# Rope tables packed into partition blocks, and merge-phase weights staged in device memory

**Profile.** The page is one execution under the profiler, slowest core; times in us unless marked ns, Lnnn a source line. Parts: engine busy times, 40 slices in busy tenths (PEclk is TensorE's granted clock), DMA queues, the critical chain, the costliest instruction groups (busy, mean ns, idle before and its releaser), DMA issues.

```text
span 3677.1 us, 42526 instructions; the slowest of 8 cores (3667.2 to 3677.1 us)
## 1 busy us (share of the span) xinstructions
PE 2703.0 (74%) x12278; PEld 1139.2 (31%) x12512; DVE 1769.3 (48%) x2161; ACT 1658.2 (45%) x2248; POOL 802.2 (22%) x419
## 2 busy tenths in 40 slices
PE   1046539999999999916677778568878787786976
PEld 0022213333333333303333333223333243332422
DVE  6445544455545544436666666333333434334342
ACT  1112208999999999902323233223233232332322
POOL 0000011100000000087676761202122121211212
PEclk9567759999999999958888888879999798998988
DMA  3312125500000000010000000153333233423322
GB/s 66 74 31 63 41 23 53 49 1 1 1 1 1 1 1 1 1 15 4 3 4 4 4 1 1 35 120 115 100 133 95 100 111 100 130 89 112 110 94 89
DMA packets 153694, 181.76 MB, mean 49 GB/s; under 512 B 88448, under 2 KB 91392, under 8 KB 153472
## 3 DMA queue, kind: packets, MB, share of 16 engines
q1 hardware_dynamic: 88224, 140.86, 12.5%
q0 software_dynamic: 65248, 38.18, 6.8%
HBM read 183.63 MB, written 27.26 MB: 57 GB/s over the span
## 4 chain that ended last, share of the span: by engine, by line
PE 60%; DVE 15%; issue 9%; DMA 8%; POOL 4%; ACT 2%; DVEq 0%; SPq 0%; POOLq 0%; ACTq 0%
PE psp L542 12%; PE psp L522 11%; PE psp L1041 8%; PE psp L981 4%; PE psp L1048 4%; DMA out<-ot 4%; PE psp L375 4%; PE psp L842 3%; DVE mt L1017 2%; PE psp L858 2%; POOL ot L1088 2%; PE psp L845 2%; PE psp L844 2%; PE psp L863 2%; PE psp L861 2%
## 5 line engine op out<-in xcount | busy, mean ns | idle before, releaser
L537 ACT ACTIVATE PTp<-psp 128x1024 bf16<-128x1024 f32 x1024 | 951.2, 1087 | 59.5 <-PE psp L522 59.3
L522 PE MATMUL psp<-QT,KT 96*128 96x512 bf16 x2048 | 614.2, 381 | 3.2 <-DVE QT L496 3.2
L542 PE MATMUL psp<-PTp,VA 128*128 128x512 bf16 x1965 | 593.0, 379 | 12.0 <-DVE VA L212 4.5
L210 ACT CAST S<-psp 128x512 bf16<-128x512 f32 x320 | 185.6, 586 | 458.6 <-PE psp L823 334.6
L1041 PE MATMUL psp<-c_hT,wg 128*128 128x512 bf16 x1504 | 359.8, 379 | 8.5 <-ACT gt L1044 6.9
L981 PE MATMUL psp<-c_hT,wz 128*128 128x512 bf16 x1003 | 270.3, 428 | 88.7 <-DVE c_hT L330 42.9
L556 DVE RECIPROCAL rinv<-psp 64x512 f32<-64x512 f32 x64 | 214.7, 3355 | 187.1 <-PE psp L542 183.4
L1044 ACT ACTIVATE gt<-psp,bg 128x512 bf16<-128x512 f32 x192 | 131.2, 687 | 312.5 <-PE psp L1041 312.3
L522 PEld LDWEIGHTS psp<-QT,KT 96*128 96x128 bf16 x2048 | 192.6, 97 | 244.3 <-issue 21.0
L542 PEld LDWEIGHTS psp<-PTp,VA 128*128 128x128 bf16 x2048 | 166.5, 97 | 308.2 <-issue 210.0
L212 DVE CAST S<-psp 128x512 bf16<-128x512 f32 x320 | 219.3, 690 | 82.8 <-PE psp L823 32.0
(11 more groups left out here) (237 smaller groups left out, 3606.3 us busy)
## 6 DMA issues: line engine op xcount, KB each, us to landing
wg<-wsc SPq DMA_DIRECT2D x192, 256.0 KB, 2.7
wz<-wsc SPq DMA_DIRECT2D x64, 512.0 KB, 3.8
xt<-x SPq DMA_DIRECT2D x32, 512.0 KB, 3.9
c_xt<-x SPq DMA_DIRECT2D x32, 512.0 KB, 5.3
xr<-x SPq DMA_DIRECT2D x32, 512.0 KB, 4.0
out<-ot POOLq DMA_DIRECT2D x32, 512.0 KB, 5.8
wsc<-w_in POOLq DMA_DIRECT2D x40, 256.0 KB, 4.3
wbr<-w_br POOLq DMA_DIRECT2D x3, 1024.0 KB, 13.6
```

Source lines behind the costliest of these rows:

```text
L210: op("act", R, W, lambda e: e.copy(out=out_ap, in_=in_ap))
L522: i_ = e.matmul(PS[2 * j + i][:, :], lhsT=Kt[0:96, kt * 128:(kt + 1) * 128], rhs=Qt[0:96, :], start=True, stop=True)
L537: op("act", ["PS%d" % (2 * j), "PS%d" % (2 * j + 1)], [ptn], lambda e: e.activation(out=pt[:], in_=PSP[j][:, :], func=AF.Exp, scale=scale))
L542: i_ = e.matmul(pv[:, :], lhsT=Va[:, kt, :], rhs=pt[:, i * 512:(i + 1) * 512], start=(kt == 0), stop=(kt == NT - 1))
```

**Timings so far.**

| what | value |
|---|---|
| time before, median of 2 runs | 3686.52 us (3685.07 to 3687.96) |
| the profiled execution, its time | 3678.43 us |
| its span, slowest core | 3677.1 us |
| PE busy | 2703.0 us (74%) |
| DVE busy | 1769.3 us (48%) |
| ACT busy | 1658.2 us (45%) |
| POOL busy | 802.2 us (22%) |
| load of one branch weight, 1 MB in bf16, issue to landing | 13.6 us (median of 3) |
| copy of one 256 KB weight block to scratch | 4.3 us (median of 40) |

**Task.**

```python
cos, sin = rope_tables(positions)
h = rms_norm(x, pre_norm[l])
proj = jnp.einsum('bld,dc->blc', h, w_in[l])
u_ssm, z_ssm, c_q, c_kv, k_rope, z_mla, q_mem, z_mem, gate_logits = split_columns(proj)
...
merged = (gates[:, :, 0] * ((jax.nn.silu(z_ssm) * y_ssm) @ w_branch_ssm[l])
          + gates[:, :, 1] * ((jax.nn.silu(z_mla) * y_mla) @ w_branch_mla[l])
          + gates[:, :, 2] * ((jax.nn.silu(z_mem) * y_mem) @ w_branch_mem[l]))
out = merged @ w_out[l]
x = x + rms_norm(out, post_norm[l])
```

**Change tried.** The position row is loaded as four blocks of 1024 into four groups of 32 partitions; the tables are built in one pass at a quarter of their former length, and the products read the partition group that belongs to their 512 positions. In phase M four more copies convert the branch and output weights into scratch tensors. In phase C SyncE's queue loads these, in place of the GpSimd queue's converting loads.

```diff
+    wbsc = nc.dram_tensor("wbsc", [3, 128, 4, D], BF16, kind="Internal").ap()
+    wosc = nc.dram_tensor("wosc", [128, 8, D], BF16, kind="Internal").ap()
...
-        cosT = kb.sb(esA, "cosT", [128, L], F32)
-        sinT = kb.sb(esA, "sinT", [128, L], F32)
+        cosT = kb.sb(esA, "cosT", [128, L // 4], F32)
+        sinT = kb.sb(esA, "sinT", [128, L // 4], F32)
+
+        def rope_tab(tab, c):
+            blk = c // 2
+            return tab[32 * blk:32 * blk + 32, (c % 2) * 512:(c % 2) * 512 + 512]
...
-            RC = 1024
+            RC = L // 4
...
-            for rc in range(L // RC):
-                rs_ = slice(rc * RC, (rc + 1) * RC)
-                dma("sp", [], ["pos_i"], pos_i[:], pos[:, rs_].partition_broadcast(128))
-                op("dve", ["pos_i"], ["ang"], lambda e: e.tensor_copy(out=ang[:], in_=pos_i[:]))
...
+            for blk in range(4):
+                dma("sp", [], ["pos_i"], pos_i[32 * blk:32 * blk + 32, :], pos[:, blk * RC:(blk + 1) * RC].partition_broadcast(32))
+            op("dve", ["pos_i"], ["ang"], lambda e: e.tensor_copy(out=ang[:], in_=pos_i[:]))
...
-                    op("dve", [pkan, "cosT"], ["tm1"], lambda e: e.tensor_tensor(out=tm1[64:96, :], in0=pka[64:96, :], in1=cosT[64:96, cs], op=ALU.mult))
+                    op("dve", [pkan, "cosT"], ["tm1"], lambda e: e.tensor_tensor(out=tm1[64:96, :], in0=pka[64:96, :], in1=rope_tab(cosT, c), op=ALU.mult))
...
+                for b_ in range(3):
+                    dma("pool", [], ["wbsc"], wbsc[b_], w_br[b_].rearrange("(k p) c -> p k c", p=128))
+                dma("pool", [], ["wosc"], wosc, w_out.rearrange("(k p) c -> p k c", p=128))
...
         for b in range(3):
-            dma("pool", [], ["wbr"], wbr[:, b], w_br[b].rearrange("(k p) c -> p k c", p=128))
-        dma("pool", [], ["wo"], wo[:], w_out.rearrange("(k p) c -> p k c", p=128))
+            dma("sp", ["wbsc"], ["wbr"], wbr[:, b], wbsc[b])
+        dma("sp", ["wosc"], ["wo"], wo[:], wosc)
```

More of the change, by code:

```diff
@@ new lines, in build @@
+            for blk in range(4):
+                dma("sp", [], ["pos_i"], pos_i[32 * blk:32 * blk + 32, :], pos[:, blk * RC:(blk + 1) * RC].partition_broadcast(32))
+            op("dve", ["pos_i"], ["ang"], lambda e: e.tensor_copy(out=ang[:], in_=pos_i[:]))
+            op("dve", ["ang", "ccols"], ["ang"], lambda e: e.tensor_scalar(out=ang[:], in0=ang[:], scalar1=ccols[:, 0:1], scalar2=None, op0=ALU.mult))
+            for which, tab, tn, scale_ap in (("sin", sinT, "sinT", ccols[:, 1:2]), ("cos", cosT, "cosT", 1.0)):
+                if which == "cos":
+                    op("dve", ["ang"], ["ang"], lambda e: e.tensor_scalar(out=ang[:], in0=ang[:], scalar1=math.pi / 2, scalar2=None, op0=ALU.add))
+                op("dve", ["ang"], ["t1"], lambda e: e.tensor_scalar(out=t1[:], in0=ang[:], scalar1=1.0 / TWO_PI, scalar2=None, op0=ALU.mult))
+                op("dve", ["t1"], ["ki"], lambda e: e.tensor_copy(out=ki[:], in_=t1[:]))
+                op("dve", ["ki"], ["t1"], lambda e: e.tensor_copy(out=t1[:], in_=ki[:]))
+                op("dve", ["t1", "ang"], [tn], lambda e: e.scalar_tensor_tensor(out=tab[:], in0=t1[:], scalar=-C1, in1=ang[:], op0=ALU.mult, op1=ALU.add))
+                op("dve", ["t1", tn], [tn], lambda e: e.scalar_tensor_tensor(out=tab[:], in0=t1[:], scalar=-C2, in1=tab[:], op0=ALU.mult, op1=ALU.add))
+                op("dve", [tn], [tn], lambda e: e.tensor_scalar(out=tab[:], in0=tab[:], scalar1=-math.pi, scalar2=math.pi, op0=ALU.max, op1=ALU.min))
+                op("act", [tn, "ccols"], [tn], lambda e: e.activation(out=tab[:], in_=tab[:], func=AF.Sin, scale=scale_ap))
@@ L409, in build @@
                     op("dve", [pkvn, "rkv", "gkv"], ["ckvnT%d" % c], lambda e: e.scalar_tensor_tensor(out=ckvnT[:, cs], in0=pkv[:, :], scalar=gkv[:, 0:1], in1=rkv[:], op0=ALU.mult, op1=ALU.mult))
-                    op("dve", [pkan, "cosT"], ["tm1"], lambda e: e.tensor_tensor(out=tm1[64:96, :], in0=pka[64:96, :], in1=cosT[64:96, cs], op=ALU.mult))
-                    op("dve", [pkbn, "sinT"], ["tm2"], lambda e: e.tensor_tensor(out=tm2[64:96, :], in0=pkb[64:96, :], in1=sinT[64:96, cs], op=ALU.mult))
+                    op("dve", [pkan, "cosT"], ["tm1"], lambda e: e.tensor_tensor(out=tm1[64:96, :], in0=pka[64:96, :], in1=rope_tab(cosT, c), op=ALU.mult))
+                    op("dve", [pkbn, "sinT"], ["tm2"], lambda e: e.tensor_tensor(out=tm2[64:96, :], in0=pkb[64:96, :], in1=rope_tab(sinT, c), op=ALU.mult))
                     op("dve", ["tm1", "tm2"], ["krT%d" % c], lambda e: e.tensor_tensor(out=krT[64:96, cs], in0=tm1[64:96, :], in1=tm2[64:96, :], op=ALU.add))
@@ L493, in gen_q @@
                     copy_op("dve", [qan], [Qn], Qt[0:64, :], qa[0:64, :])
-                    op("dve", [qan, "cosT"], ["tq1"], lambda e: e.tensor_tensor(out=tq1[64:96, :], in0=qa[64:96, :], in1=cosT[64:96, qs], op=ALU.mult))
-                    op("dve", [qan, "sinT"], ["tq2"], lambda e: e.tensor_tensor(out=tq2[64:96, :], in0=qa[96:128, :], in1=sinT[64:96, qs], op=ALU.mult))
+                    op("dve", [qan, "cosT"], ["tq1"], lambda e: e.tensor_tensor(out=tq1[64:96, :], in0=qa[64:96, :], in1=rope_tab(cosT, qg), op=ALU.mult))
+                    op("dve", [qan, "sinT"], ["tq2"], lambda e: e.tensor_tensor(out=tq2[64:96, :], in0=qa[96:128, :], in1=rope_tab(sinT, qg), op=ALU.mult))
                     op("dve", ["tq1", "tq2"], [Qn], lambda e: e.tensor_tensor(out=Qt[64:96, :], in0=tq1[64:96, :], in1=tq2[64:96, :], op=ALU.add))
@@ L903, in phase_c @@
     PS, PSB, uT, ymlaT, kmemT, vmem, ones_b, ident_b = (G[k] for k in ("PS", "PSB", "uT", "ymlaT", "kmemT", "vmem", "ones_b", "ident_b"))
-    w_br, w_out, b_gate, post_norm, x, out, wsc = (G[k] for k in ("w_br", "w_out", "b_gate", "post_norm", "x", "out", "wsc"))
+    w_br, w_out, b_gate, post_norm, x, out, wsc, wbsc, wosc = (G[k] for k in ("w_br", "w_out", "b_gate", "post_norm", "x", "out", "wsc", "wbsc", "wosc"))
     hT_norm, hT_tr, dump, copy_op, evac_eng = G["hT_norm"], G["hT_tr"], G["dump"], G["copy_op"], G["evac_eng"]
```

**Effect.** The edit saved 0.76% of the run time.

The changed kernel takes 3658.49 us (median of 11 runs, beside 3684.67 us for 10 runs of the kernel before). Compared run with run the ratio is 0.9924, with a 95% interval of 0.9912 to 0.9935: 28 us faster, between 24 and 32 us. The profiled execution took 3658.16 us. These two medians are over all runs; every other comparison in this study leaves out the runs in which one half of the chip was granted a lower clock (the medians are then 3654.35 us of six runs and 3683.28 us of eight), and where that happened in a profiled execution only the cores of the other half are read.

The account below looks back on a forecast made before the run. VectorE's table building was taken to bound the start, and waits for inputs and weights crowded by converting loads the merge phase's start. Gains of 39 + 4 = 43 us gave 3644 us, range 3624 to 3665 us.

Parts of the forecast that it names:

- The 42 us: Program start: one VectorE table pass of 14.0 us remains of four, so 42 us leave the path.
- The position loads, forecast to end 3 us later: Program start: four small position loads follow one another at some 2 us each, ending about 3 us later than one.
- the memory weights would be no limit: Program start: memory-key weights land 20.8 us after issue, before TensorE asks for them at 34 us or so.
- The staged weights, forecast to gain 4 us: Start of the merge phase: 5 MB read instead of 10 MB, ahead of the inputs; net gain 4 us.
- the first input tile 12 us later: Start of the merge phase: first input tile estimated 12 us later, with weights on the same queue ahead of the inputs.
- nearly unhindered: Start of the merge phase: second input pair and weights nearly unhindered, where the chain waited 7.1 and 7.8 us.
- the conversion costs nothing in the attention phase: Weight conversion moves into the attention phase, where ScalarE sets the pace and DMA engines idle; no cost counted.
- The strongest way to the other side: Inputs wait behind all 5 MB, 25 us more; position loads 6 us each, 18 us more; about 3 us left, 3684 us.

**Why the prediction was right in its direction and missed a third of the gain.**

**What the time came from.** The main cause of the measured gain of 28 us (24 to 32 us) is the packed tables: with them alone, and the weight loads of phase C as before, the ratio to the time before was 0.9925, against 0.9924 for the whole change. At the start of the program VectorE builds the rotary tables ahead of everything else, 14.0 us for each pass over 1024 elements per partition. Four passes became one, which takes 42 us off the path. Of these 14 us were given back at once: the first table operation started at 23.6 us instead of 9.4 us (medians of the eight cores). The rest, 28 us, is how much earlier the first matmul of the memory keys started, 50.2 us instead of 78.0 us. That this equals the whole gain is partly chance: later stretches won some 7 us more, and the staged weights lost some 6 us.

**The 42 us** were forecast from four passes of 14.0 us, of which one stays, and came out so: VectorE built the tables for 56.2 us before and for 14.1 us after.

**The position loads, forecast to end 3 us later "at some 2 us each", ended 14 us later.** This term was mis-sized by 11 us, the most of all. With the 10 us by which the staged weights missed (below) and the 7 us or so that later stretches won unforeseen, it makes the way from the forecast gain of 43 us to the measured 28 us: 43 - 11 - 10 + 7 = 29. That the forecast missed by no more than 15 us is thus partly luck. The change splits one load of 512 KB into four of 128 KB that write one tile name, so each waits for the one before. The forecast took some 2 us for each. The chain of waits shows 4.59, 8.14, 5.69 and 3.70 us, beside the 2 MB load of the memory weights. Both halves were tested. With the four freed from one another, the first table operation started at 13.7 us, though each load took 9.2 us. With the memory weights held back and the loads still in a row, it started at 14.1 us, and three of the four loads took 2.5 to 2.7 us. Either way the kernel took about 3646 us, some 8 us below the changed kernel's 3654 us, so it takes both to make the cost: waits in a row, and each about doubled by a bulk load. The Trainium skill, in "DMA: Bandwidth & Descriptors", section "Issuing engines are not separate DMA queues", says that transfers started from different engines run on the same 16 DMA engines and interleave. The trace agrees: the position loads go out on SyncE's queue and the weights on GpSimd's, and the former took 5.1 us (median) beside the latter, against 2.7 us with the latter held back.

**That the memory weights would be no limit**, as they land before TensorE asks for them, held: they landed 19.8 us after issue, and their first matmul came at 50 us.

**The staged weights, forecast to gain 4 us, lose about 6 us.** Alone, with the old tables, they made the kernel slower by 1.5 to 10 us (ratio 1.0016). In the profiled executions the first projection of phase C then comes 52.8 us after the end of the scan instead of 39.7 us, and the first gate product 106.6 us instead of 99.3 us. The forecast had the first input tile 12 us later, which is about what happened (it was first used 34.0 us after the end of the scan's last copy on the slowest core, against 22.6 us on the slowest core before). What failed is the second half of that step, that the second pair of inputs and the first weights would come "nearly unhindered" and more than make this up. The wait for the second pair did go (7.1 us before), but on the slowest core TensorE still waited 3.7 and 3.7 us for projection weights, where it had waited 7.8 us. Of the nearly 12 us by which the first projection came later in the changed kernel only about 6 us were won back by the first gate product. The cause is the order in one queue. The 5 MB of staged weights are issued ahead of the inputs, two of the three branch loads wait 13 us in all for the one before, and a 512 KB issue behind the weights then holds the queue for 10 us. With the same loads moved behind the inputs, the first projection came 33.6 us after the scan instead of 51.3 us, and the kernel's ratio fell to 0.9899. With only the waits among the three loads taken away it came at 47.6 us, and the 512 KB issue held the queue for 15.3 us instead. Before the change these weights came through GpSimd's queue, and none of them stood in front of the inputs on SyncE's. That the conversion costs nothing in the attention phase held: with the staged weights alone the scan ended at 2365.1 us, against 2366.0 us before.

**What stays open.** The parts do not add up to the microsecond. By what the staged weights lose, the packed tables alone should be some 6 us faster than the whole change. The first gate product does come earlier with them alone, 100.8 us after the scan instead of 105.3 us, yet the two kernels take the same time; their intervals leave room for 8 us either way. The 7 us of later stretches are two that came out shorter in the profiled execution of the changed kernel: from the memory keys to the first projection of phase A it took 111.1 us instead of 114.6 us (the kernels of the other runs lie between 111.7 and 114.2 us, with no order that the edits explain), and the tail of the scan took 4 us less, told of below. From the first gate product to the last residual addition the medians of the profiled executions differ by 6 us (1202 to 1208 us) without any edit there. Sending the staged weights over a third queue was not tried.

**The strongest way to the other side** named both terms that went wrong: position loads of 6 us each (18 us; 14 us were measured) and inputs behind all 5 MB (25 us; 12 us at the first projection, 6 us at the first gate). It had the mechanisms; its sizes were too large. Its sum does not quite hold either: 42 - 18 - 25 gives -1 us, and the 3 us that it leaves need the forecast gain of 4 us counted beside its opposite.

**What to carry to other kernels.**

Splitting one transfer into pieces that write one tile name turned one latency into four in a row here, and the latency to count with was the one beside the bulk load that ran then: 22 us in all, where 12 us did with the bulk load held back, and also with a name for each piece. Moving a load to another queue changes what stands behind it: halving the bytes read for the weights of phase C did not help the inputs that now queued behind them. Before a transfer is made cheaper, look in the timeline of its new queue for what will be issued after it and when that is needed.

**What the runs showed of the hardware.**

One 512 KB issue on SyncE's queue (the post-norm gain) held the queue for 10.3 us with loads of 1 MB and 2 MB issued just ahead of it, and for 15.3 us with 5 MB ahead of it. With only a 12 KB load ahead of it, it took 2.7 us, and 5.2 us in the kernel before, where GpSimd's queue was loading and converting the weights at the time. So the time to issue one transfer was no fixed cost here: it grew with what was under way.

A stretch that no edit touches changed by 4 us with the granted clock of TensorE. From the last matmul at line 844 (852 after the change), which belongs to the scan's last forward pass, to the first matmul after the scan it took 110.2 or 110.3 us on 6 of 8 cores before and on 6 of 8 with the staged weights alone, and 105.9 to 106.1 us on all eight cores of the changed kernel and of every other run with the packed tables. The windows show three stretches of 35 us from that matmul on, of core 6 before and then of core 0 after; after the stretch come its length and the busy time with (x count) of PE, PEld, DVE, ACT and POOL, then the granted clock, the DMA share and GB/s.

```profile
2215.80:2250.80 35.00, 23.77 (x112) 11.08 (x112) 17.23 (x23) 0.81 (x2) 8.21 (x5) 0.89 0.00 0
2250.80:2285.80 35.00, 31.20 (x168) 13.27 (x171) 23.66 (x34) 15.63 (x27) 0.00 (x0) 0.77 0.00 1
2285.80:2320.80 35.00, 30.78 (x145) 13.57 (x146) 17.34 (x21) 9.47 (x17) 0.00 (x0) 1.00 0.00 1
```

```profile
2190.90:2225.90 35.00, 23.75 (x112) 11.06 (x112) 17.24 (x22) 0.93 (x2) 8.01 (x5) 0.89 0.00 0
2225.90:2260.90 35.00, 31.43 (x188) 14.24 (x192) 27.44 (x39) 18.84 (x33) 0.00 (x0) 0.92 0.00 1
2260.90:2295.90 35.00, 26.55 (x124) 11.64 (x124) 13.66 (x16) 8.71 (x16) 0.00 (x0) 0.96 0.00 1
```

In the first stretch TensorE does the same work at the same mean clock, 0.89. In the second the mean is 0.77 before, a mix of the two levels of 1.2 and 2.4 GHz with more time at the lower one, and 0.92 after, and 20 matmuls fewer are done before. The two other cores of the kernel before, with the same instructions, were granted 0.91 in that stretch and took 106.2 us, so the time goes with the clock. Why the lower clock was seen only without the packed tables was not tried.
